# Latent attention with exponentials scaled in rows, pairs of heads made as channels, and output products between heads

## The diff under test

The latent attention gets a loop of its own on each engine. VectorE multiplies the exponentials of a head by the inverse sums while they are still in rows. TensorE loads the values of a head (64 columns) and moves the transposed weights past them, so that two heads fill the 128 channels of one block; ScalarE and VectorE split that block into high and low, with no transposes. Of `bmix` only the memory heads (blocks 6 and 7) are still turned, between the first heads. The products of the first output half run one block of rows at a time (`way_out`) between the heads, in the order 6, 7, 0, 1, 2, and 3, 4, 5 after them. The exponentials get four buffers, the channels another place, and splits of weight slots move: those of VectorE from the end of the latent attention into the memory attention, one of ScalarE likewise.

```diff
--- before.py
+++ after.py
@@ -193,7 +193,7 @@
 
 FULL = [(0, 0, 4), (1, 0, 4), (0, 4, 4), (1, 4, 4)]
 TURNS = {"mix": FULL, "mem": FULL, "mixed": FULL, "mem2": FULL, "oc": FULL, "lat": [(0, 0, 2), (1, 0, 2)],
-         "qlat": [(0, 0, 4), (1, 0, 4)], "bmix": FULL}
+         "qlat": [(0, 0, 4), (1, 0, 4)], "bmix": [(0, 6, 2), (1, 6, 2)]}
 
 SPLITS = {"cross": 1, "ffn0": 1, "n1": 1, "ffn1": 1, "kvb": 2, "ffn2": 1}
 
@@ -302,6 +302,10 @@
         self.pt = Signal(nc, "weights_t", **iters)
         self.pv = Signal(nc, "values_weighed", **iters)
         self.o = Signal(nc, "heads_out", **iters)
+        self.weighed = Signal(nc, "exps_normed", l=MLA_HEADS)
+        self.pair_made = Signal(nc, "head_pairs_made", l=MLA_HEADS // 2)
+        self.pair_hi = Signal(nc, "head_pairs_hi", l=MLA_HEADS // 2)
+        self.pair_lo = Signal(nc, "head_pairs_lo", l=MLA_HEADS // 2)
         self.rw_signals()
 
     def rw_signals(self):
@@ -417,7 +421,7 @@
         self.MH, self.ML = work("mem_channels_hi", 24, [P, KT, S], F32R), work("mem_channels_lo", 32, [P, KT, S], F32R)
         self.MG = work("mem_channels_gained", 32, [P, KT, S])
         self.OC = {n: (work(f"{n}_channels_hi", kb, [P, KT, S], F32R), work(f"{n}_channels_lo", kb + 8, [P, KT, S], F32R))
-                   for n, kb in (("mixed", 64), ("oc", 8), ("bmix", 8))}
+                   for n, kb in (("mixed", 64), ("oc", 8), ("bmix", 33))}
         self.OC["amix"] = (work("amix_channels_hi", 36, [P, KT, S], F32R), work("amix_channels_lo", 60, [P, KT, S], F32R))
         self.sq = {n: work(f"squares_{n}", kb, [P, KT, S]) for n, kb in (
             ("cross", 0), ("ffn0", 24), ("n1", 8), ("n1_2", 16), ("ffn1", 8), ("kvb", 24), ("ffn2", 24), ("last", 24))}
@@ -502,7 +506,7 @@
                 "qlat": (self.QH, self.QL)}.get(stage) or self.OC[stage]
 
     def turn_bank(self, stage, n):
-        return (4, 5, 0, 1)[n] if stage == "mem" else (4, 6)[n] if stage == "lat" else (7, 6)[n] if stage == "qlat" else 4 + n
+        return (4, 5, 0, 1)[n] if stage == "mem" else (4, 6)[n] if stage == "lat" else (7, 6)[n] if stage == "qlat" else n if stage == "bmix" else 4 + n
 
     def turned_blocks(self, stage, n):
         m = TURNS[stage][n][2]
@@ -588,7 +592,7 @@
     def exps(self, tag, j):
 
         n, step, _, _, total, _ = self.attention(tag)
-        size, slot = 384 if total == 384 else 512, j % (4 if step == 2 else 2)
+        size, slot = 384 if total == 384 else 512, j % (4 if step == 2 or tag == "l" else 2)
         return self.ebuf[:, slot * size:slot * size + total]
 
     def values_bank(self, tag, j):
@@ -1151,14 +1155,78 @@
             kept("bq2")
             turn_heads(11, k.dve_once.at("q_turned", 5), k.pt.at("m1", 3))
     attention("m1", beside_m1)
-    PE.wait_ge(*k.o.all("m1"))
-    PE.wait_ge(*k.ht_v.all("l"))
-    PE.wait_ge(*k.ht_a.all("l"))
-    attention("l", lambda i: warm(8, 0) if i == 0 else None)
+
+    def way_out(kk, blocks, first=False, final=False):
+
+        i, at = divmod(kk, 4)
+        u, x = k.of["bout0"][i][0], k.OC["bmix"]
+        PE.wait_ge(k.lo_done, u + 1)
+        if kk < 6:
+            PE.wait_ge(*k.pair_hi.at("l", kk))
+            PE.wait_ge(*k.pair_lo.at("l", kk))
+        for m_ in blocks:
+            for p_, (low, w) in enumerate(PASSES):
+                m = matmul(k.product_block("bout0", m_), w[:, u % RING, at * 512 + m_ * P:at * 512 + (m_ + 1) * P], x[low][:, kk, :],
+                           first and p_ == 0 and m_ % 2 == 0, final and p_ == 2 and m_ % 2 == 1)
+            if final and m_ == 1:
+                m.then_inc(k.blocks.sem, 1)
+        return m
+
+    def latent_pair(n):
+
+        b = bank[2 + n % 2]
+        for h in (2 * n, 2 * n + 1):
+            PE.wait_ge(*k.pt.at("l", h))
+        if n >= 2:
+            PE.wait_ge(*k.pair_lo.at("l", n - 2))
+        for j in range(2):
+            for q in range(2):
+                h = 2 * n + q
+                pt = k.ptbuf[:, q * 512 + 2 * P * j:q * 512 + (2 + j) * P]
+                m = matmul(b[64 * q:64 * q + 64, j * P:S], k.values_of("l", h, j), pt, j == 0, j == 1)
+        m.then_inc(k.pair_made.sem, 1)
+
+    def latent_attention():
+        _, _, spans, off, total, _ = k.attention("l")
+        beside = {2 * j + 3 + i: (kk, (2 * i, 2 * i + 1)) for j, kk in enumerate((6, 7, 0, 1, 2)) for i in range(2)}
+        for i in range(MLA_HEADS + 2):
+            if i < MLA_HEADS:
+                if i % 2 == 0:
+                    for n in (i // 2, 6 + i // 2):
+                        PE.wait_ge(*(k.ht_a if n % 2 else k.ht_v).at("l", n // 2))
+                if i < 2:
+                    PE.wait_ge(*(k.ht_v if i else k.ht_a).at("l", 4))
+                else:
+                    PE.wait_ge(*k.maxed.at("l", i - 2))
+                for tok in range(NT):
+                    lhs, rhs = k.logit_operands("l", i, tok, 0)
+                    m = matmul(bank[4 + i % 2][:, off[tok]:off[tok] + spans[tok]], lhs, rhs, True, True)
+                m.then_inc(k.qk.sem, 1)
+            if i == 0:
+                turns("bmix", (0, 1), k.o.all("m1"))
+            if i == 3:
+                PE.wait_ge(*k.ch_lo.all("bmix"))
+            if i in beside:
+                way_out(*beside[i], first=i < 5)
+            if i >= 4 and i % 2 == 0:
+                latent_pair(i // 2 - 2)
+            if 2 <= i:
+                j = i - 2
+                PE.wait_ge(*k.weighed.at("l", j))
+                if j >= 2:
+                    PE.wait_ge(*k.pt.at("l", j - 2))
+                else:
+                    PE.wait_ge(*(k.ht_a if j else k.ht_v).at("l", 5))
+                e = k.exps("l", j)
+                for c in range(0, total, P):
+                    m = nc.tensor.transpose(bank[6 + j % 2][:, c:c + P], e[:, c:c + P], ident)
+                m.then_inc(k.e_turned.sem, 1)
+        way_out(3, range(4)).then_inc(k.used, 1)
+        latent_pair(5)
+        way_out(4, range(4))
+        way_out(5, range(4), final=True).then_inc(k.used, 1)
+    latent_attention()
     PE.wait_ge(*k.maxed.all("l"))
-    PE.wait_ge(*k.pt.all("l"))
-    turns("bmix", (0, 1, 2, 3), k.o.all("l"), k.o.all("m1"))
-    channel_job("bout0", k.OC["bmix"], "bmix")
     channel_job("bout1", k.OC["bmix"])
     feed_forward(2)
 
@@ -1900,8 +1968,12 @@
         if i >= len(last):
             for n in ((4, 6), (8, 10))[i - len(last)]:
                 heads_copied("l", n, k.latent_heads(n), QK)
+            if i == len(last):
+                product("bq2", 0)
             return
         rows_of(last[i])
+        if i == 3:
+            product("bq1", 0)
         if i >= 2:
             heads_copied("l", 2 * (i - 2), k.latent_heads(2 * (i - 2)), QK)
         if i:
@@ -1912,9 +1984,49 @@
         if i < 2:
             product(last[i], 0)
     attention("m1", beside_m1)
-    attention("l", lambda i: product("bq1", 0) if i == 11 else None)
-    product("bq2", 0)
-    channels_lo("bmix", (0, 1, 2, 3))
+
+    def latent_attention():
+        _, _, spans, off, total, _ = k.attention("l")
+        high, low = k.OC["bmix"]
+
+        def stat(j):
+            return k.stats[:, j % 4, :]
+        for i in range(MLA_HEADS + 4):
+            if i < MLA_HEADS:
+                V.wait_ge(*k.qk.at("l", i))
+                if i == 0:
+                    V.wait_ge(*k.pool_once.all("causal"))
+                if i >= 2:
+                    V.wait_ge(*k.exped.at("l", i - 2))
+                for tok in range(NT):
+                    cols = slice(off[tok], off[tok] + spans[tok])
+                    r = V.tensor_tensor_reduce(out=k.lbuf[:, i % 2, cols], in0=bank[4 + i % 2][:, cols], in1=k.causal[:, cols],
+                                               scale=-k.scale_of("l"), scalar=HUGE, op0=ALU.add, op1=ALU.min,
+                                               accum_out=stat(i)[:, tok:tok + 1])
+                    if tok == 0:
+                        k.dve.mark(r)
+                r.then_inc(k.maxed.sem, 1)
+            if i == 0:
+                channels_lo("bmix", (0, 1))
+            if 1 <= i <= MLA_HEADS:
+                j = i - 1
+                V.wait_ge(*k.exped.at("l", j))
+                V.reciprocal(stat(j)[:, 4:6], stat(j)[:, 2:4]).then_inc(k.inverse.sem, 1)
+                V.wait_ge(*k.inverse.at("l", j))
+                E = k.exps("l", j)
+                for tok in range(NT):
+                    cols = slice(off[tok], off[tok] + spans[tok])
+                    r = V.tensor_scalar(E[:, cols], E[:, cols], stat(j)[:, 4 + tok:5 + tok], None, ALU.mult)
+                    if tok == 0:
+                        k.dve.mark(r)
+                r.then_inc(k.weighed.sem, 1)
+            if i >= 5 and i % 2:
+                n = (i - 5) // 2
+                V.wait_ge(*k.pair_hi.at("l", n))
+                V.tensor_tensor(low[:, n, :], bank[2 + n % 2][:, 0:S], high[:, n, :].bitcast(F32), ALU.subtract).then_inc(k.pair_lo.sem, 1)
+            if i == 11:
+                lo(k.of["bout1"][0][0] + 1)
```

(34 more changed lines are left out.)

## The computation

```python
def causal_mla_attention(q_nope, q_rope, k_nope, k_rope, v):
    ...
    def block(args):
        qn, qr, blk = args
        s = (jnp.einsum('bqhd,bkhd->bhqk', qn, k_nope, preferred_element_type=jnp.float32)
             + jnp.einsum('bqhd,bkd->bhqk', qr, k_rope, preferred_element_type=jnp.float32)) * scale
        q_pos = blk * Q_BLOCK + jnp.arange(Q_BLOCK)
        s = jnp.where(key_pos[None, :] <= q_pos[:, None], s, -jnp.inf)
        p = jax.nn.softmax(s, axis=-1).astype(v.dtype)
        return jnp.einsum('bhqk,bkhd->bqhd', p, v)
...
            o = causal_mla_attention(q_nope, q_rope, k_nope, k_rope, v_mla)
            m = memory_attention(heads(q_mem, MEM_HEADS), mem_n, b_mem_kv[j])
            x = x + jnp.concatenate([o, m], axis=-1) @ b_w_out[j]
            x = x + swiglu_2(rms_norm_2(x, b_norm2_g[j]), b_ffn_gu[j], b_ffn_down[j])
```

## The kernel as it stood

| | |
|---|---|
| median of 3 runs | 1163.0 us (1162.61 to 1167.7) |
| profiled execution | 1167.67 us, span 1166.4 us |
| granted TensorE clock, mean | 0.99 |
| TensorE busy | 1126.1 us (97%) |
| VectorE busy | 730.5 us (63%) |
| ScalarE busy | 568.7 us (49%) |
| chain that ended last | PE 81%, DVE 7%, ACT 5%, issue 3%, DMA 2% |

### Profiler output for the unedited kernel

One profiled execution on the slowest core, in us unless ns is written; L12 is line 12 of the kernel. 1 busy time (PEld: TensorE's weight loads), 2 busy tenths in 40 slices (PEclk: granted clock), 3 DMA queues, 4 the chain that ended last, 5 costly groups with the idle time before them and its releaser, 6 DMA issues.

```text
span 1166.4 us, 22555 instructions
## 1 busy us (share of the span) xinstructions
PE 1126.1 (97%) x9881; PEld 1072.2 (92%) x9881; DVE 730.5 (63%) x1020; ACT 568.7 (49%) x757; POOL 73.3 (6%) x134
## 2 busy tenths in 40 slices
PE   8999999999999999999799999999999999999998
PEld 7888889789999999988688999999987889999998
DVE  5557657455665556668888755555686565755553
ACT  6355646344544444674345544433475664543343
POOL 2410011100000000300000000000030000000000
PEclk9999999999999999999899999999999999999999
DMA  7933444325545555533000555555553224545551
GB/s 259 309 143 112 165 167 175 141 97 187 186 181 181 181 183 184 204 130 123 2 3 3 194 181 181 184 188 193 190 188 142 73 73 181 181 182 185 191 193 46
DMA packets 29862, 182.70 MB, mean 157 GB/s; under 512 B 3591, under 2 KB 6872, under 8 KB 8900
## 3 DMA queue, kind: packets, MB, share of 16 engines
q1 hardware_dynamic: 24608, 174.07, 41.1%
q0 software_dynamic: 1888, 4.75, 1.5%
q10 hardware_dynamic: 3268, 2.43, 0.7%
HBM read 180.18 MB, written 1.07 MB: 155 GB/s over the span
## 4 chain that ended last, share of the span: by engine, by line
PE 81%; DVE 7%; ACT 5%; issue 3%; DMA 2%; POOL 1%; ACTq 0%; SPq 0%; DVEq 0%
PE bank L679 79%; ACT w_hi L2209 2%; DMA w_raw<-in_weights 2%; DVE w_lo L1432 1%; ACT exps L2308 1%; PE bank L874 1%; DVE inverse L2099 0%; PE bank L693 0%; DVE inverse_t L2124 0%; POOL inverse_rms_diagonals L2705 0%; PE bank L1126 0%; PE bank L1173 0%; DVE logits L1624 0%; ACTq L2383 0%; DVE x_channels_lo L1527 0%
## 5 line engine op out<-in xcount | busy, mean ns | idle before, releaser
L1432 DVE TENSOR_TENSOR w_lo<-w_raw,w_hi 128x2048 fp32r<-128x2048 f32 x159 | 362.6, 2291 | 201.7 <-ACT w_hi L2209 201.4
L2209 ACT ACTIVATE w_hi<-w_raw 128x2048 fp32r<-128x2048 f32 x163 | 310.2, 1913 | 112.0 <-DMA w_raw<-in_weights 106.7
L679 PE MATMUL bank<-x_channels_hi,w_hi 128*128 128x256 f32 x1424 | 231.0, 285 | 4.8 <-DVE proj L1502 1.3
L679 PE MATMUL bank<-x_channels_lo,w_hi 128*128 128x256 f32 x1424 | 227.5, 283 | 0.0
L679 PE MATMUL bank<-x_channels_hi,w_lo 128*128 128x256 f32 x1424 | 220.4, 278 | 0.0
L679 PEld LDWEIGHTS bank<-x_channels_hi,w_hi 128*128 128x128 f32 x1424 | 196.1, 192 | 8.6 <-issue 3.8
L679 PEld LDWEIGHTS bank<-x_channels_lo,w_hi 128*128 128x128 f32 x1424 | 193.4, 190 | 0.1
L679 PEld LDWEIGHTS bank<-x_channels_hi,w_lo 128*128 128x128 f32 x1424 | 191.4, 189 | 0.0
L679 PE MATMUL bank<-hidden_hi,w_lo 128*128 128x256 f32 x528 | 103.5, 284 | 0.0
L679 PE MATMUL bank<-hidden_hi,w_hi 128*128 128x256 f32 x528 | 102.0, 280 | 0.0
L679 PE MATMUL bank<-hidden_lo,w_hi 128*128 128x256 f32 x528 | 101.6, 279 | 0.0
(11 more groups left out here) (438 smaller groups left out, 1533.3 us busy)
## 6 DMA issues: line engine op xcount, KB each, us to landing
w_raw<-in_weights SPq DMA_DIRECT2D x163, 1024.0 KB, 4.8
mem_rows<-in_mem POOLq DMA_DIRECT2D x2, 1024.0 KB, 6.1
xn<-in_x SPq DMA_DIRECT2D x1, 1024.0 KB, 5.4
w_raw<-in_weights SPq DMA_DIRECT2D x2, 512.0 KB, 9.0
bias<-bias_rows ACTq DMA_DIRECT2D x2, 512.0 KB, 9.1
bias<-bias_rows ACTq DMA_DIRECT2D x1, 1024.0 KB, 10.9
out<-xn SPq DMA_DIRECT2D x4, 256.0 KB, 2.2
wide_masks<-in_triangle_masks POOLq DMA_DIRECT2D x1, 832.0 KB, 8.3
```

Of the source, the lines that this page charges most:

```text
L679: return nc.tensor.matmul(out, lhs, rhs, start=start, stop=stop)
L1432: V.tensor_tensor(k.w_lo[:, s, :], k.w_raw[:, s, :], k.w_hi[:, s, :].bitcast(F32), ALU.subtract).then_inc(k.lo_done, 1)
L2209: A.activation(k.w_hi[:, s, :], k.w_raw[:, s, :], ACT.Copy).then_inc(k.hi_done, 1)
```

## Timing with the edit

Run time stayed within half a per cent, down by 0.42%.

| | before | after |
|---|---|---|
| median of 18 runs | 1163.5 us (1161.24 to 1167.7) | 1158.93 us (1156.58 to 1162.8) |
| ratio after to before, 95% interval | | 0.9958 [0.9949, 0.9967] |
| span of the profiled execution | 1166.4 us | 1161.5 us |
| TensorE busy | 1126.1 us | 1119.2 us |
| VectorE busy | 730.5 us | 733.0 us |

The kernel became 4.6 us faster by the medians, and 0.42% by the ratio. TensorE is busy for 7 us less, and its mean clock in the profiled executions is 0.99 in both.

A forecast was written before the change was run, and what follows sets the result against it. TensorE was taken to bound the kernel around the change. The stage falls from 52.1 to 45.1 us; that 7 us less 1.7 us of delay in the memory attention leaves about 5.5 us: 1157.5 us, range 1152.5 to 1162.

The forecast's parts named there:

- the forecast had 7.0: From first latent logits to the end of both output halves: 52.1 us before, 45.1 us after, a 7 us gain.
- the debt of 1.7 us: Memory attention: two low splits of 2.3 us and a high one of 1.9 us move in, delaying it 1.7 us.
- TensorE's own work is all that sets the iterations: Latent attention loop: TensorE bounds it, and VectorE, even with the scaling in rows, stays shorter than TensorE's 2.35 us per iteration.
- 23.2 us for ten iterations: Latent attention after the change: the ten iterations were claimed to take 23.2 us.
- 0.76 us per head: Latent attention before: value products of a head, to be replaced by 384 moving columns at 0.67 us, saving about 0.1 us.
- The sum of the kernel before, 52.1 us: First logits at 916.8 us to the end of both output halves, taken as 946.1 + 192 x 0.119: 52.1 us.
- The fill, 3.5 us: Start of the latent attention after the change: about 3.5 us to fill, ahead of the ten iterations.
- forecast 6: Latent stage after the change: the tail, between the ten iterations and the second output half, takes 6 us.
- 1 us of handovers: Latent stage after the change: 1 us of handovers, added to fill, iterations, tail and second half.
- forecast 11.4: Second half of the output products after the change: 11.4 us.
- the hole of the splits: Behind the last latent head before: weight block split, 1.91 us on ScalarE and 2.29 us on VectorE, ahead of output products.

## Looking back

### Why the prediction was right in its time, and what it had wrong

The forecast was 1157.5 us, with a range of 1152.5 to 1162 and a gain of 5.5 us; measured were 1158.93 us and 4.6 us. The size and the direction were right, but several terms were not, and their errors nearly cancelled, which was luck: from the first logits to the feed-forward part the gain was 5.2 us where the forecast had 7.0, and the debt of 1.7 us that it set against this did not come.

**The main cause.** The change gains because 60 of the 96 products of the first output half, 7.1 us, run between the heads, in time in which TensorE would stand and wait for ScalarE. With these products behind the heads and the clock held up by dummy transposes the kernel took 1164.4 us, against 1157.66 us of the changed kernel on the same chip and 1163.62 us of the kernel before. So the place of the products is worth 6.7 us, and all the rest of the change together nothing that can be measured (ratio 1.0005 [0.9997, 1.0014]). Not that each part of the rest is worth nothing: by the traces, with dummy transposes in the products' place, the first transposes of exponentials come 2.1 us later than before, the run from them to those of the last head is 3.6 us longer, and what follows is 4.5 us shorter, as 12 of the 16 turns and the waits around them are gone. Two heads take 4.34 us with 12 products in them and 4.22 us with dummy transposes in their place; from the first transposes of exponentials to those of the last head it is 24.11 us with the 60 products and 23.73 us without. Part of the rest is what lets products stand there at all, as the kernel before has no channels of the latent heads until the last one is done. Not tried was the kernel before with only the 24 products of the memory heads moved between its heads.

**The step that TensorE's own work is all that sets the iterations: wrong.** The forecast made the loop as long as TensorE's instructions, 2.35 us per iteration. Its terms (0.67 us of logits, 0.67 us of values, 0.36 us of transposes, six products of 0.119 us) come to 2.4 us, and its 23.2 us for ten iterations to 2.32 us each; the values before it read from the chain at 0.76 us per head, where the timeline has 0.66. Measured were 2.17 us where no split disturbs the loop. There the chain of waits does stay on TensorE, and it is shorter mainly because values by pairs cost 0.40 us per head, not 0.67 us. But two heads without real output products still took 4.22 us: what sets them is a chain from the logits over minima, exponentials and ScalarE's copy of the transposed weights to the pair's value products. The forecast has no such chain in its sum. It is longer than the 3.72 us of the kernel before, and it is why 1.4 us of products cost 0.12 us in two heads. The cheaper value products gave little by themselves; with products in the loop they make room. With values at 0.66 us per head, as before, TensorE's work in two heads would be 4.34 + 2 x 0.26 = 4.9 us, an estimate from these rows that no run shows.

**The sum of the kernel before, 52.1 us: too long by 1 us.** It took all 192 products to start at 946.1 us, but the timeline shows 8 of them before that, at 944.06 and 944.61 us. Measured are 51.1 us.

**The fill, 3.5 us up to the first iteration with products: 5.3 us.** VectorE waited 1.32 us for ScalarE's high halves of the turned memory heads and worked 0.76 us on them, ahead of the minima of the second head and the scaling of the first. With that work put one head later, the first transposes of exponentials came 1.5 us earlier and the stage was 1.1 us shorter in the trace.

**The rest of the latent stage: about right.** From there the ten iterations took 22.7 us up to the end of head 10's transposes, forecast 23.2 us; the shorter iterations make room for two waits of 0.89 and 0.65 us for ScalarE, the first behind a high split. What followed up to the second output half took 6.6 us (forecast 6, and 1 us of handovers for the whole stage) and that half 11.3 us (forecast 11.4).

**The debt in the memory attention, 1.7 us: not seen.** The splits do delay the copies of heads: in the kernel before with the splits moved alone, the first logits came 0.9 us later. But the new loop waits for the heads it needs and not for all, and its first logits came 0.2 us earlier than before, as did VectorE's minima of the first head (7.8 us behind the last transposes of the memory attention, in place of 8.0 us), though VectorE worked on other heads' copies right up to them.

**The gain is not the hole of the splits.** ScalarE's 1.91 us and VectorE's 2.29 us of weight splits lay on the chain behind the last head, which makes their move a tempting reason. Moved alone they made the kernel slower, ratio 1.0017 [1.0004, 1.003]: the rows of the last heads still had to be scaled, turned and split there, so that what followed the last head became 0.5 us shorter and not 4, and each high split between heads cost a wait of 1.08 us.

**The last step.** The stage shows 5.4 us less from the memory attention on, the spans 4.9 us less: the part behind it took 198.9 us in place of 198.5 us.

**The clock.** The products between the heads also keep TensorE's clock up. With them behind the heads and nothing in their place, the granted clock fell to 0.50 (1.2 GHz) in a wait of 2.30 us (the 5 us in which this wait begins have TensorE busy for 2.99), and the kernel took 1172.0 us; with dummy transposes, busy 4.12 of 5 us in that stretch, it stayed at 1.00 and took 1164.4 us. The ratios to the kernel before, 1.0055 and 1.0005, make that about 6 us. By the Trainium skill, "TensorE: Matmul & The Clock Gate", in "What's actually happening", a gate passes a share of the clock's pulses by how busy the engine has been of late, and the table there has two states, half and full. The trace agrees: whole stretches at 0.50 and at 1.00, and logits of a head at 1.49 and 0.82 us.

### What to carry to other kernels

Where short heads run through several engines, work that does not hold up the loop's own chain (here a product with channels already made) can be nearly free inside the loop, even if the loop looks full: measure the loop once with cheap dummy work in its place, which separates the wait that is filled from the clock that is held up. Judge a cheaper instruction by whether its engine sets the pace; the value products fell from about 0.66 us (the mean of 0.71 and 0.62 us from start to start) to 0.40 us per head, and all of the change without the place of the products gained nothing that could be measured. And don't read a split or a copy on the chain of waits as its own price: moved alone, these made the kernel slower.

### What was unexpected about the hardware

With the values as the stationary side (64 columns) and the transposed weights moving (384 columns), one head takes 0.40 us in float32, where the logits, with 128 stationary columns, 96 rows in place of 128 and as many moving columns, take 0.67 us. The order of two heads that fill different halves of the output's channels made no difference (0.80 and 0.81 us a pair). Why the narrower side is cheaper was not tried.

In the kernel with the products behind the heads TensorE's clock fell to 0.50, though in the latent heads the engine was never idle for longer than 2.30 us at a time. A wait of 2.27 us ahead of the first transposes of exponentials left it at 1.00, in this kernel as in the changed one. Between the two waits the engine stood twice more for long, for 0.99 and 1.24 us. After 5 us with TensorE busy for 4.74 us the clock was back at 0.99 (941 to 942 us), in a stretch in which the engine was busy for 0.25 us only, and ahead of 945 us it fell once more. What decides between such cases was not tried.
